# Even columns of a triangular inverse: one full transpose per head in place of two half-width products with the identity

**Profile.** One profiled execution on the slowest core, in us unless ns is written; L12 is line 12 of the kernel. 1 busy time (PEld: TensorE's weight loads), 2 busy tenths in 40 slices (PEclk: granted clock), 3 DMA queues, 4 the chain that ended last, 5 costly groups with the idle time before them and its releaser, 6 DMA issues.

```text
span 1535.1 us, 35025 instructions
## 1 busy us (share of the span) xinstructions
PE 1502.3 (98%) x15687; PEld 890.6 (58%) x15687; DVE 541.6 (35%) x763; ACT 374.4 (24%) x597; POOL 166.0 (11%) x170
## 2 busy tenths in 40 slices
PE   8999999999999998999999999999999999999997
PEld 7778888777878787734444344344344344444444
DVE  5754455576857676502022021021021101210221
ACT  5554443474646463201000000000000000000000
POOL 0100000124423234001001000010010010010000
PEclk9999999999999999999999999999999999999998
DMA  9337555543242305589999999999999999999991
GB/s 341 112 104 257 181 185 183 178 151 111 83 138 69 124 1 220 209 320 407 419 417 419 411 415 420 403 418 420 407 419 421 403 419 420 409 419 418 402 420 61
DMA packets 113099, 450.40 MB, mean 293 GB/s; under 512 B 11136, under 2 KB 42400, under 8 KB 82240
## 3 DMA queue, kind: packets, MB, share of 16 engines
q1 hardware_dynamic: 109424, 437.10, 72.8%
q0 software_dynamic: 3536, 11.14, 1.9%
HBM read 440.87 MB, written 7.34 MB: 292 GB/s over the span
## 4 chain that ended last, share of the span: by engine, by line
PE 90%; DVE 6%; ACT 1%; POOL 1%; issue 1%; DMA 0%; SPq 0%; POOLq 0%; DVEq 0%; ACTq 0%
PE banks L2047 38%; PE banks L2062 19%; PE banks L1534 8%; PE banks L1536 8%; PE banks L1535 8%; DVE cvall L1221 3%; PE banks L1963 1%; PE banks L1953 1%; PE banks L1944 1%; DVE wlo L1020 1%; PE banks L2001 1%; PE banks L1663 1%; PE banks L1608 1%; DMA X<-in_x_dram 0%; PE banks L1972 0%
## 5 line engine op out<-in xcount | busy, mean ns | idle before, releaser
L2047 PE MATMUL banks<-ring,xg 128*32 128x512 f32 (+1 forms) x6144 | 581.1, 539 | 0.0
L2047 PEld LDWEIGHTS banks<-ring,xg 128*32 128x32 f32 x6144 | 198.8, 110 | 369.8 <-issue 367.1
L2062 PE MATMUL banks<-ring,ehT 128*32 128x256 f32 x5376 | 293.0, 379 | 0.0
L1357 DVE TENSOR_TENSOR ehid<-banks,esil 64x1536 f32<-64x1536 f32 (+1 forms) x32 | 79.9, 2497 | 565.0 <-ACT esil L945 564.6
L2062 PEld LDWEIGHTS banks<-ring,ehT 128*32 128x32 f32 x5376 | 174.6, 110 | 120.0 <-issue 7.4
L945 ACT ACTIVATE esil<-banks 64x1536 f32<-64x1536 f32 (+1 forms) x32 | 39.4, 1277 | 698.1 <-PE banks L2047 698.1
L1020 DVE TENSOR_TENSOR wlo<-raw,whi 128x2048 fp32r<-128x2048 f32 x74 | 173.5, 2345 | 79.8 <-ACT whi L695 79.7
L1534 PE MATMUL banks<-whi,xhi 128*128 128x512 f32 x448 | 182.4, 407 | 2.2 <-DVE xlo L1112 1.9
L1536 PE MATMUL banks<-whi,xlo 128*128 128x512 f32 x448 | 175.3, 391 | 0.0
L1535 PE MATMUL banks<-wlo,xhi 128*128 128x512 f32 x448 | 175.0, 391 | 0.0
L695 ACT CAST whi<-raw 128x2048 fp32r<-128x2048 f32 x74 | 141.1, 1907 | 48.7 <-PE banks L1536 44.3
(11 more groups left out here) (315 smaller groups left out, 1217.5 us busy)
## 6 DMA issues: line engine op xcount, KB each, us to landing
ring<-in_moe_w_down_dram SPq DMA_DIRECT2D x112, 1024.0 KB, 10.8
ring<-in_moe_w_gate_dram SPq DMA_DIRECT2D x64, 1024.0 KB, 10.8
ring<-in_moe_w_up_dram SPq DMA_DIRECT2D x64, 1024.0 KB, 11.9
ring<-in_moe_w_gate_dram SPq DMA_DIRECT2D x64, 768.0 KB, 8.2
ring<-in_moe_w_up_dram SPq DMA_DIRECT2D x64, 768.0 KB, 9.7
raw<-in_dn_w_in_dram SPq DMA_DIRECT2D x16, 1024.0 KB, 5.1
raw<-in_ffn_w_gate_dram SPq DMA_DIRECT2D x22, 512.0 KB, 4.1
raw<-in_ffn_w_up_dram SPq DMA_DIRECT2D x22, 512.0 KB, 5.1
```

Of the source, the lines that this page charges most:

```text
L1357: i = dve.tensor_tensor(ehid[64 * s:64 * s + 64, 0:TILES * n_].rearrange("p (t k j) -> p t k j", t=TILES, k=k_), by_row(products, s), by_r ...
L2047: p_ = pe.matmul(bank[3 * s + t][TILE * q:TILE * (q + 1), 0:n_], xg[:, t, k, :], w[q // 2][:, s, q % 2, :], start=k == 0, stop=k == KT - 1)
L2062: i = pe.matmul(token_tile(6, t, q, 256), ehT[c][:, h_:h_ + TILE], w[:, at_:at_ + 256], start=c == 0 and m == 0 and k == 0 and t % 2 == 0, ...
```

**Old kernel.**

| what | before |
|---|---|
| median of 3 timed runs | 1538.48 us |
| profiled execution, its own time | 1536.89 us |
| span of the trace | 1535.1 us |
| PE busy over the span | 1502.3 us (98%) |
| PE busy in 400 to 470 us (DeltaNet, second group) | 69.21 of 70 us |
| VectorE and ScalarE busy in the same stretch | 47.83 and 36.24 us |
| PE busy in 584 to 606 us (levels of the last group) | 18.29 of 22 us |
| PE busy in 700 to 1100 us (experts) | 400 of 400 us |
| share of the 16 DMA engines in 606 to 650 / 700 to 1100 us | 0.56 / 1.01 |

**Computes.**

```python
a_low = jnp.where(strict, jnp.einsum('bhnid,bhnjd->bhnij', k_beta, k) * decay, 0.0)
eye = jnp.eye(CHUNK, dtype=q.dtype)
t_inv = lax.linalg.triangular_solve(eye + a_low, jnp.broadcast_to(eye, a_low.shape),
                                    left_side=True, lower=True, unit_diagonal=True)
u = t_inv @ (v * beta[..., None])
w = t_inv @ (k_beta * jnp.exp(gc)[..., None])
```

**Patch.**

`Ec` is laid out head by head with the two token blocks side by side (2 x 64 = 128 columns) instead of block by block. In levels 1 to 5, TensorE turns the 128 x 128 tile of a head with one transpose, which fills all 128 partitions of the result; before, two matmuls with the identity as the moving operand filled 64 partitions each. Level 6, which reads `TT` itself, keeps the two matmuls. ScalarE's copies into `Ec` are as many and as large, at other addresses.

```diff
-    Ec = at("Ec", 8 * 64, W0 + 10)[:, :].rearrange("p (n f) -> p n f", n=8)
+    Ec = at("Ec", 8 * 64, W0 + 10)[:, :].rearrange("p (h b f) -> p h b f", h=GH, b=TB)
...
-                                i = act.copy(of_blocks(Ec[:, n_, :], lv, None), of_blocks(TT[:, n_, :], lv, 0))
+                                i = act.copy(of_blocks(Ec[:, 2 * q:2 * q + 2, b, :], lv, None), of_blocks(TT[:, n_, :], lv, 0))
...
                         for h in (2 * q, 2 * q + 1):
+                            if lv < LEVELS - 1:
+                                i = pe.transpose(bank[q][:, h % 2 * P:(h % 2 + 1) * P],
+                                                 Ec[:, h, :, :].rearrange("p b f -> p (b f)"), ident)
+                                continue
                             for b in range(TB):
                                 i = pe.matmul(bank[q][64 * b:64 * b + 64, h % 2 * P:(h % 2 + 1) * P],
-                                              (Ec if lv < LEVELS - 1 else TT)[:, 4 * b + h, 0:64], ident, start=True, stop=True)
+                                              TT[:, 4 * b + h, 0:64], ident, start=True, stop=True)
                         i.then_inc(sem("T_psum"), 1)
```

**Effect.** New time over old: 1.0015, so close to no change.

The change made the kernel slightly slower: a median of 1539.17 us (22 executions, 1535.6 to 1543.49) against 1537.63 us (22 executions, 1535.87 to 1541.17) of the kernel before. The ratio is 1.0015, 95% interval 1.0008 to 1.0021. The forecast was 1532.5 us.

A forecast was written before the change was run, and what follows sets the result against it. TensorE was taken to set the pace in the first three groups (busy 69.21 of 70 us). Gains of 4.4, 1.5 and 0.8 us sum to 6.7, less 0.7 in reserve: 1532.5 us, between 1529.5 and 1536.5 us.

The forecast's parts named there:

- The cost of the turn: Turning a level's even columns: four transposes at 0.109 us, 0.44 us instead of 0.88, so 0.44 us less on TensorE.
- Groups 0 to 2: Groups 1 and 2 gain in full, 10 levels x 0.44 = 4.4 us; group 0, mixed, gives 1.5 us.
- a reserve of 0.7 us: Taken off the 6.7 us sum for places where VectorE, arriving at the same time as before, ends last.
- A drain between the half-width P and the full-width transposes: Rival: about 0.2 us in each of 20 levels on TensorE, nothing left or about 1 us lost, 1539.5 us; no own chance.
- The first three groups' earlier start is kept by the experts: Experts start with a full weight ring, loads released by TensorE's progress, so the earlier start lasts to the end.
- The last group: Levels 1 and 2 wait for VectorE's panel split, 2.20 us, and give nothing; levels 3 to 5 give 0.8 us.
- The gain of levels 3 to 5: Last group: an earlier first half, about 0.38 us instead of 0.66 to ScalarE's copy, 0.27 us less a level.

**Why the prediction was wrong.**

The main cause of the measured outcome is TensorE's clock in the last of the four head groups. The change takes work off TensorE in a stage where it already waits for VectorE, and there the granted clock falls from 1.00 (2.4 GHz) to 0.50 (1.2 GHz) for some 27 us (from about 587 to 614 us in the profiled execution). The stretch of the last group takes 40.89 us instead of 31.79, 9.10 us more, which is more than the 4.68 us by which it begins earlier. A further 1.62 us of that execution's time is lost around the router, where a second low clock lasts longer; what lengthens it is not shown. With the old half-width products put back in the last group alone, the kernel takes 1532.24 us (ratio 0.9971 to before, 0.9962 to 0.9981) and no execution of ten has a low mean clock. With the transposes in the last group alone it takes 1543.91 us (1.0035, 1.0021 to 1.0049), and all five executions have a low one. By these medians the last group costs the kernel after some 7 us (1539.17 against 1532.24) and the other three give 5.2.

Point by point:

- The cost of the turn (turning the even columns with four full transposes a level instead of sixteen half-width instructions): the prediction had 0.44 us less on TensorE a level. Right: in the middle of the second group a level is 0.46 us shorter from the product P to the next projection step.
- Groups 0 to 2, where projection steps fill most waits: forecast 1.5 + 4.4 = 5.9 us before a reserve of 0.7 us for the whole, measured 1.03 + 2.10 + 2.13 = 5.26 us, by the start of the next group's transposes. The mechanism was right and the size slightly high. One level shows where some stays: in the first level of the second group the projection step waits until VectorE's split ends, 0.19 us, and only 0.24 us of the level is gained.
- A drain between the half-width P and the full-width transposes was the forecast's way to the other side, at 0.2 us a level. It is there, at 0.10 us, and it is no reason for the outcome: in those groups 0.10 us stood before at the other end of the turn, in front of the full-width projection step (0.98 us against 0.88).
- The first three groups' earlier start is kept by the experts: right. They take equally long in all traces, and with the last group as before the gain of 5.2 us (1537.4 to 1532.24) is that of the first three groups.
- The last group: this is the step that failed. The prediction said that its first two levels "wait for VectorE's split of a panel [...] and give nothing; levels 3 to 5 give 3 x 0.27 = 0.8 us". The first two levels do give nothing in length: from the transposes of T to the level-2 product with Tc it is 9.16 us before and after. But it took for granted that work removed from an engine that waits is free, and put nothing for the clock. In place of 0.8 us gained the group took 9.10 us more. The thinning itself looks small: in the 3 us around the longest wait TensorE is busy for 1.19 us before and 1.04 us after, and the wait is 1.67 us before and 1.96 us after.
- The gain of levels 3 to 5, 0.27 us each, was also too large where the clock holds: one level takes 3.07 us instead of 3.15 in the trace with spare products in the first two levels only. ScalarE's copy could start 0.47 us after the first transpose, where the forecast had 0.38 us (0.66 us before), and P to the first transpose took 0.10 us more (0.83 against 0.73).

In the profile of the kernel before, the granted clock is 1.00 throughout these levels. Nothing there said that it was near falling; that the kernel already has 14 and 4 spare products behind the last group, and 13 and 8 behind the router's small products, was a hint that the clock needs tending there.

The Trainium skill, TensorE: Matmul & The Clock Gate, Part 4: PE-mode transpose, says that a transpose doesn't count as busy for the clock in the way a product does. If they counted for nothing, issuing them twice should not help. The runs don't bear that out: the change as it is has a low mean clock in 22 of 22 executions, while with each transpose issued twice in the last group eight of ten executions kept a mean clock of 0.993 or more, and ordinary full-width products in their place, of about the same length, did no better (five of ten). The Trainium skill, TensorE: Matmul & The Clock Gate, HAM oscillation — how this bites in real kernels, tells of a kernel whose clock falls in the waits for data between its bursts of products. Here too the fall lies at a wait, for VectorE, of 1.96 us. But the length of the wait doesn't sort the runs: the clock held in the kernel before at 1.67 us, and fell behind a wait of 1.46 us with full-width products in the transposes' place.

What stays open is what exactly holds the clock. That the transposes in the last group bring the low clock is shown; that they do so by leaving TensorE too little work is argued, from two versions that gave it work back (issuing each transpose twice, and spare products in all five levels). Half-width products held the clock in every execution (0 low of 10), doubled transposes mostly (2 of 10 low), full-width products of about the same length in half. TensorE's busy time around the longest wait doesn't sort them: 1.19 of 3 us with the half-width products, whose clock held, and 1.54 in the traced execution of the full-width ones, whose clock fell. And the same kernel can keep the clock in one execution and lose it in the next (five and five of ten with full-width products), so something that differs between executions also takes part. The samples are small, and only one execution of each kernel has a trace. Nor is it shown why the clock came back after about 3 us in the trace with doubled transposes and only after some 27 us in the change's, with TensorE busy 2.87 of 3 us and more in most of it. A version without VectorE's split in levels 1 and 2, which would take away the wait itself, wasn't tried.

**What to carry to other kernels.**

An engine's work in front of a wait is not free to remove when the engine is TensorE: before counting a saving there as neutral, find its longest waits and ask what half the clock would cost over the stage behind them (here 9.10 us in the profiled execution, for about 0.44 us of work taken out of each of five levels). The busy share and the length of the wait did not tell beforehand that the clock was near falling; it took the granted clock of several executions. Where a saving helps in one stage and lands in a latency-bound one too, apply it by stage: in groups 0 to 2 alone the same change gave 0.9971. Where it must stand in both, spare products in the freed time can bring the clock back: in all five levels they gave 0.9957 in four executions, at 0.07 us a level in level 3; in two levels only, half of ten executions still had the low clock.

**What the runs showed of the hardware.**

- A single full transpose of 32-bit data is one instruction at 0.109 us from start to start, and a half-width product with the identity two instructions at 0.055 us each on average: they start in pairs, one pair every 0.11 us. So the transpose halves the time, and the fuller width alone (full-width products, two instructions a head, 0.11 us from start to start) does not.
- A granted clock of 0.50 stayed for about 27 us while TensorE was busy for 2.87 to 3.00 of every 3 us in most stretches, and with full-width products in the transposes' place it stayed from about 586 to 606 us with 3.00 of every 3 us from 588 us on.
- The clock held through a wait of 1.67 us in the kernel before, and fell behind one of 1.46 us with full-width products in the transposes' place.
- Executions of one kernel fall into two kinds by this clock: with spare products in levels 1 and 2 five took 1530.62 to 1532.77 us and five 1536.22 to 1540.04 us. A median over ten of such a kernel says less than the two groups do.
